# A mixture-of-experts kernel: weight loads in the order in which their slots fall free, and flags and ranks read elsewhere on VectorE and ScalarE

## The chip, the cores and the metric

The kernel runs on one core of one Trainium2 chip. The metric is device time in microseconds, the median of three runs: 3032.2 us before the change, with runs from 3028.77 to 3037.52 us. Lower is better.

## The reference, cut to what matters

The reference is one block of a diffusion backbone: a token mixer (a gated DeltaNet beside a spatial gate) over 1024 latent and 256 context tokens, and then a mixture of experts over the 1024 latent tokens. The change touches the mixture of experts alone:

```python
logits = (h @ router_w + router_b).astype(jnp.float32)
top_v, top_i = lax.top_k(logits, TOP_K)            # 4 of 32 experts
...
# assignments sorted by expert into expert-pure blocks
gu = xblk @ w_gu[e] + b_gu[e]                      # 1024 x 2048, float32
gate = jnp.minimum(gu[:, ::2], SWIGLU_LIMIT)
up = jnp.clip(gu[:, 1::2], -SWIGLU_LIMIT, SWIGLU_LIMIT)
act = (up + 1.0) * gate * jax.nn.sigmoid(SWIGLU_ALPHA * gate)
return act @ w_down[e] + b_down[e]                 # 1024 x 1024, float32
```

Each of the 32 experts has 8 MB of gate and up weights and 4 MB of down weights, and all of them are read once.

## The kernel before, in words

The kernel is written with one hand-made instruction stream for each engine and semaphores between them. The mixture of experts runs over blocks of 64 rows that belong to one expert each; with these inputs there are 82 blocks. A block whose expert differs from that of the block before is called new. The table `meta` holds, for each block t, its expert (at t + E_AT) and whether it is new (at t + NEW_AT); `rank_of` holds how many experts came before; `start_of` (before the change) holds the first block of an expert. All are rows in on-chip memory, and an engine's sequencer reads a number of them into a register with `value_load`.

The weights come in chunks of 1 MB: eight gate-and-up chunks (k = 0 to 7) and four down chunks (j = 0 to 3) for an expert. A chunk passes four stages:

- SP, the queue engine, issues the load into a staging slot. There are five slots for gate and up (chunk k goes to slot k mod 5, tile `hT`, line 564) and four for down (tile `qkv`, line 568).
- ScalarE (ACT) writes the high half in 16 bits (`high_gate_up`, line 1080; `high_down`, line 1086).
- VectorE (DVE) writes the low half, which is what rounding left (`low_gate_up`, line 1594, counted by `s_glo`; `low_down`, line 1599, counted by `s_dlo`). After that the slot is free.
- TensorE (PE) multiplies the block with both halves (`gate_up`, lines 2074 to 2076; `down`, lines 2091 to 2093), chunk by chunk. The halves are kept on chip once, so that the blocks of one expert share them and the next expert's chunk k can be split only when PE has done chunk k of the last block of the old one.

For a block that isn't new, DVE raises `s_glo` and `s_dlo` itself, by 8 and 4, so that the counts follow the block number.

All engines run a loop over t. In turn t, PE does `gate_up(t + 1)`, the turns of rows, and `down(t)`. DVE and ACT prepare the gate and up chunks of block t + 2 if it is new: four before the clamped SwiGLU of block t + 1 and four behind it when block t isn't new, two before and six behind when it is. DVE reads the sums of block t + 1 (`read_gate_up`, lines 1632 and 1633, which frees the sums for PE's next block and is counted by `s_gr`) and does `swiglu` (lines 1639 to 1645; ACT does the sigmoid in the middle, line 1112). GpSimd (POOL) makes the low half of the activation (line 763), gathers rows and adds the results.

SP's order before is: for each t, the down chunks of block t, then the gate and up chunks 0 to 7 of block t + 2, each behind a wait for its slot:

```python
for k in range(GK):
    if k >= GS:
        sp.wait_ge(s_glo, t * GK + (k + 1 - GS))
    elif k + GS < GK:
        sp.wait_ge(s_glo, first * GK + (k + GS + 1))
    else:
        sp.wait_ge(s_glo, first * GK + (k + 1))
    gate_up_chunk(e, k)
```

So chunk 0 waits for chunk 5 of the old expert, chunks 1 and 2 for 6 and 7, and chunks 3 and 4, whose slots were free before, stand behind them in the queue.

Of the kernel before, what the change touches and what calls it, by code (L numbers as in the profile page):

```python
# [40 lines left out]
NB = 100  # L41
# [71 lines left out]
def hybrid_block(nc, x, c, ctx_in, c_ctx, w_ada, b_ada, norm_g, w_in, conv_w, a_log, dt_bias,  # L113
# [3 lines left out]
    with es:  # L117
# [136 lines left out]
        start_of = cols[0:1, 0:MAXB + 1].bitcast(I32)  # L254
# [245 lines left out]
        def _(sp):  # L500
# [71 lines left out]
            def load_gate_up(t):  # L572
                with sp.If(table(meta, t + NEW_AT, 1) > 0):
                    e, first = table(meta, t + E_AT, NE - 1), table(start_of, t - 1, MAXB)
                    for k in range(GK):

                        if k >= GS:
                            sp.wait_ge(s_glo, t * GK + (k + 1 - GS))
                        elif k + GS < GK:
                            sp.wait_ge(s_glo, first * GK + (k + GS + 1))  # L580
                        else:
                            sp.wait_ge(s_glo, first * GK + (k + 1))
                        gate_up_chunk(e, k)
                sp.sem_inc(s_idle, 1)

            def load_down(t):
                with sp.If(table(meta, t + NEW_AT, 1) > 0):
                    e, first = table(meta, t + E_AT, NE - 1), table(start_of, t - 1, MAXB)
# [21 lines left out]
            load_gate_up(1)  # L610
            load_gate_up(2)
# [177 lines left out]
        def _(act):  # L789
# [399 lines left out]
            with act.Fori(1, MAXB) as t:  # L1189
                with act.If(t <= nprev):  # L1190
                    new0 = flag(t)
                    new1, r1 = flag(t + 1), rank_before(t + 1)
                    new2, r2 = flag(t + 2), rank_before(t + 2)
# [4 lines left out]
                    next_gate_up(t + 2, new2 > new0, r2, PAIR)  # L1198
                    copy_xT(t + 2)
# [23 lines left out]
        def _(dve):  # L1223
# [305 lines left out]
            expert_f, new_f, rank_f, start_f = (meta_f[:, i * NB:(i + 1) * NB] for i in range(4))  # L1529
# [5 lines left out]
            link(dve.tensor_copy(start_f, ps[0:1, 4, 256:256 + NB]))  # L1535
            link(dve.tensor_copy(rank_of, rank_f))
            link(dve.tensor_copy(start_of, start_f[:, 0:MAXB + 1]))
# [67 lines left out]
            def next_gate_up(t, wanted, part, old=0):  # L1605
                with dve.If(wanted):
                    r = rank_before(t)
# [7 lines left out]
            def next_down(t):  # L1615
                with dve.If(flag(t) > 0):
                    r = rank_before(t)
# [38 lines left out]
            new = flag(1)  # L1656
            next_gate_up(1, new > 0, range(4), 4)
# [4 lines left out]
            next_gate_up(1, new > 0, LAST, 4)  # L1662
            for j in range(DK):
                low_down(0, j)
            new = flag(2)
            next_gate_up(2, new > 0, range(4), 4)
            read_gate_up(1)
            swiglu(1)
            next_gate_up(2, new > 0, LAST, 4)
# [12 lines left out]

# [14 lines left out]
        def _(pe):  # L1697
# [316 lines left out]
            pe.matmul(ps[0:1, 4, 256:256 + NB], startf, active, start=True, stop=True).then_inc(s_cnt, 1)  # L2014
# [132 lines left out]
```

## Time and profile before

| | |
|---|---|
| median of 3 runs | 3032.2 us (3028.77 to 3037.52) |
| the profiled execution | 3041.98 us, of which the span of the profile is 3039.1 us |
| mixture of experts, first to last reading of a block's sums by DVE | 1215.1 to 2971.3 us |
| TensorE busy | 2647.0 us (87% of the span) |
| VectorE busy | 1814.0 us (60%) |
| ScalarE busy | 1539.8 us (51%) |
| moved by DMA | 536.83 MB, 177 GB/s over the span |

Busy shares are means over stages with different limits. What matters is which wait ends last in the stretch that the change touches, and that is read from the rows below: when an engine's instruction started, how long it was idle before it, and what ended that idle time.

### The profile page before, as it was taken

To read this page: it belongs to the slowest core of one execution; us is meant where nothing else is said; L and a number is where in the kernel's file an instruction comes from. 1 tells how busy PE (TensorE), PEld (TensorE's weight loads), DVE (VectorE), ACT (ScalarE), POOL (GpSimd) and SP (SyncE) were. 2 spreads that over 40 slices of the span, in tenths; PEclk is the share of its full clock that TensorE was granted. 3 is DMA by queue.
4 is the path that set the end of the run, shared out by engine and by line. 5 is a ranking of instruction groups with operands and counts; after the bars stand their busy time and mean duration, and the time that the engine had idled before them with its cause. 6 is when DMAs were issued, how large, how long until landed. Compare 5 with 4: busy or idle time off the path is not lost. (4 is left out here: it accounts for less than half of the span.)

```text
span 3039.1 us, 133413 instructions
## 1 busy us (share of the span) xinstructions
PE 2647.0 (87%) x55749; PEld 2281.9 (75%) x55749; DVE 1814.0 (60%) x2083; ACT 1539.8 (51%) x1822; POOL 779.4 (26%) x572
## 2 busy tenths in 40 slices
PE   8999988989898895799879998788999988789963
PEld 2444547878888444799879998788999988789862
DVE  2353974454544466667697628878173567773884
ACT  3423534333333434566685526766273566763773
POOL 1211004454452011122222312223122213222212
PEclk9999998999999996999999999999999999999986
DMA  9400000000000326667697618979164568884795
GB/s 367 162 28 30 1 8 32 25 17 24 17 24 28 113 84 242 248 227 272 241 374 284 241 28 297 339 271 331 38 238 147 191 228 317 297 305 129 277 358 183
DMA packets 124465, 536.83 MB, mean 177 GB/s; under 512 B 12524, under 2 KB 13536, under 8 KB 91600
## 3 DMA queue, kind: packets, MB, share of 16 engines
q1 hardware_dynamic: 107104, 481.80, 42.1%
q0 software_dynamic: 14464, 47.79, 7.2%
q10 hardware_dynamic: 2832, 6.37, 0.6%
q8 instruction: 42, 0.69, 0.1%
q14 instruction: 23, 0.19, 0.0%
HBM read 496.99 MB, written 38.92 MB: 176 GB/s over the span
## 5 line engine op out<-in xcount | busy, mean ns | idle before, releaser
L2074 PE MATMUL ps<-qkv,weights 128*128 128x64 f16 x10496 | 971.3, 195 | 173.3 <-DVE qkv L1633 70.8
L2074 PEld LDWEIGHTS ps<-qkv,weights 128*128 128x128 f16 x10496 | 937.7, 99 | 193.0 <-issue 104.4
L2075 PE MATMUL ps<-qkv,weights 128*128 128x64 f16 x10496 | 970.7, 195 | 9.0 <-issue 7.9
L2076 PE MATMUL ps<-qkv,weights 128*128 128x64 f16 x10496 | 970.6, 195 | 6.0 <-issue 4.7
L2075 PEld LDWEIGHTS ps<-qkv,weights 128*128 128x128 f16 x10496 | 938.5, 99 | 10.1 <-issue 10.1
L2076 PEld LDWEIGHTS ps<-qkv,weights 128*128 128x128 f16 x10496 | 938.8, 99 | 7.0 <-issue 6.9
L1594 DVE SCALAR_TENSOR_TENSOR weights<-hT,weights 128x2048 f16<-128x2048 f32 x256 | 601.0, 2402 | 220.8 <-ACT weights L1080 209.0
L1080 ACT ACTIVATE weights<-hT 128x2048 f16<-128x2048 f32 x256 | 520.6, 2087 | 90.5 <-DMA hT<-in_w_gu_dram 86.8
L2091 PE MATMUL ps<-qkv,weights 128*128 128x64 f16 x5248 | 477.0, 193 | 13.1 <-DVE weights L1599 11.3
L2092 PE MATMUL ps<-qkv,weights 128*128 128x64 f16 x5248 | 476.9, 193 | 2.6 <-issue 2.4
L2093 PE MATMUL ps<-qkv,weights 128*128 128x64 f16 x5248 | 476.9, 193 | 0.1
L2091 PEld LDWEIGHTS ps<-qkv,weights 128*128 128x128 f16 x5248 | 461.6, 98 | 17.7 <-DVE weights L1599 13.4
L2092 PEld LDWEIGHTS ps<-qkv,weights 128*128 128x128 f16 x5248 | 461.4, 98 | 2.9 <-issue 1.1
L2093 PEld LDWEIGHTS ps<-qkv,weights 128*128 128x128 f16 x5248 | 461.2, 98 | 2.7 <-issue 2.0
L1599 DVE SCALAR_TENSOR_TENSOR weights<-qkv,weights 128x2048 f16<-128x2048 f32 x128 | 305.8, 2448 | 98.1 <-issue 86.8
L763 POOL TENSOR_TENSOR qkv<-qkv 128x512 f16<-128x512 f32 x82 | 143.6, 1751 | 839.7 <-ACT qkv L1117 839.7
L1858 PE MATMUL ps<-weights 128*128 128x128 f32 x1920 | 246.0, 289 | 7.1 <-ACT weights L996 5.4
L1086 ACT ACTIVATE weights<-qkv 128x2048 f16<-128x2048 f32 x128 | 236.1, 1903 | 24.9 <-DMA qkv<-in_w_down_dram 16.5
L1858 PEld LDWEIGHTS ps<-weights 128*128 128x128 f32 x1920 | 235.9, 201 | 14.2 <-ACT weights L996 8.7
L1104 ACT ACTIVATE qkv<-ps 128x1024 f16<-128x1024 f16 x83 | 84.9, 1023 | 296.4 <-PE ps L2062 292.5
L750 POOL DMA_INDIRECT qkv<-h_scratch,idx x84 | 113.8, 1355 | 441.2 <-PE ps L2062 339.0
L1632 DVE TENSOR_TENSOR qkv<-ps,same 128x512 f32<-128x512 f32 x82 | 56.2, 686 | 273.8 <-PE ps L2076 273.8
(357 smaller groups left out, 4071.6 us busy)
## 6 DMA issues: line engine op xcount, KB each, us to landing
hT<-in_w_gu_dram SPq DMA_DIRECT2D x256, 1024.0 KB
qkv<-in_w_down_dram SPq DMA_DIRECT2D x128, 1024.0 KB
weights<-in_w_ada_dram SPq DMA_DIRECT2D x12, 2048.0 KB, 17.8
qkv<-in_w_in_dram SPq DMA_DIRECT2D x4, 2048.0 KB, 7.7
hT<-decay_rows SPq DMA_DIRECT2D x20, 256.0 KB, 3.3
hT<-beta_rows SPq DMA_DIRECT2D x20, 256.0 KB, 4.0
qkv<-in_x_dram ACTq DMA_DIRECT2D x8, 512.0 KB, 6.5
weights<-in_w_in_dram SPq DMA_DIRECT2D x2, 2048.0 KB, 15.2
```

What stands on the lines that cost most here:

```text
L763: pool.tensor_tensor(al, act_n, ah, ALU.subtract).then_inc(s_al, 1)
L1080: act.activation(ghi[k], gstage[k % GS].rearrange("p (f b) -> p b f", b=2), ACT.Copy, scale=WSCALE).then_inc(s_ghi, 1)
L1086: act.activation(dhi[j], dstage[j].rearrange("p (j n) -> p j n", j=2), ACT.Copy, scale=WSCALE).then_inc(s_dhi, 1)
L1594: dve.scalar_tensor_tensor(glo[k], gstage[k % GS].rearrange("p (f b) -> p b f", b=2), WSCALE, ghi[k], ALU.mult, ALU.subtract).then_inc(s_g ...
L1599: dve.scalar_tensor_tensor(dlo[j], dstage[j].rearrange("p (j n) -> p j n", j=2), WSCALE, dhi[j], ALU.mult, ALU.subtract).then_inc(s_dlo, 1)
L1858: last = pe.matmul(out[:, h, :], lhsT(h), rhs(h), start=True, stop=True)
L2074: pe.matmul(dst, ghi[k][:, b, c], xT[:, 0, k, :], start=first, stop=False, skip_group_check=True)
L2075: pe.matmul(dst, ghi[k][:, b, c], xT[:, 1, k, :], start=False, stop=False, skip_group_check=True)
L2076: last = pe.matmul(dst, glo[k][:, b, c], xT[:, 0, k, :], start=False, stop=end, skip_group_check=True)
L2091: pe.matmul(dst, dhi[j][:, i, c], ah[:, f, :], start=first, stop=False, skip_group_check=True)
L2092: pe.matmul(dst, dhi[j][:, i, c], al[:, f, :], start=False, stop=False, skip_group_check=True)
L2093: last = pe.matmul(dst, dlo[j][:, i, c], ah[:, f, :], start=False, stop=end, skip_group_check=True)
```

## The change

On SP, a new expert's loads are split into two groups. Right behind the own chunks 5 to 7 of an expert come chunks 3, 4, 0, 1, 2 of the following expert, each behind the wait for its slot, and right after the low halves of its down chunks come the following expert's down chunks. The table `start_of` becomes `next_of`, which holds the first block of the following expert. On DVE and ACT each turn reads each flag and rank once. DVE's `next_down`, which stood at the head of turn t for block t, stands at the foot of turn t for block t + 1. ACT reads the flag and rank of block t + 1 behind the chunks that come before `copy_xT`.

```diff
             def load_gate_up(t):
-                with sp.If(table(meta, t + NEW_AT, 1) > 0):
-                    e, first = table(meta, t + E_AT, NE - 1), table(start_of, t - 1, MAXB)
-                    for k in range(GK):
...
+                e = table(meta, t + E_AT, NE - 1)
+                for k in range(GS, GK):
+                    sp.wait_ge(s_glo, t * GK + (k - GS + 1))
+                    sp.sem_inc(s_idle, 1)
+                    gate_up_chunk(e, k)
+                sp.sem_inc(s_idle, 1)
+
+            def load_gate_up_ahead(t):
+                after = table(next_of, t, MAXB)
+                with sp.If(after <= nlast):
+                    e = table(meta, after + E_AT, NE - 1)
+                    for k in AHEAD:
+                        sp.wait_ge(s_glo, t * GK + (k + GS + 1 if k + GS < GK else k + 1))
+                        sp.sem_inc(s_idle, 1)
                         gate_up_chunk(e, k)
                 sp.sem_inc(s_idle, 1)
 
-            def load_down(t):
...
+            def load_down_ahead(t):
+                after = table(next_of, t, MAXB)
+                with sp.If(after <= nlast):
+                    e = table(meta, after + E_AT, NE - 1)
                     for j in range(DK):
-
-                        sp.wait_ge(s_dlo, first * DK + (j + 1))
+                        sp.wait_ge(s_dlo, t * DK + (j + 1))
+                        sp.sem_inc(s_idle, 1)
                         down_chunk(e, j)
                 sp.sem_inc(s_idle, 1)
 
+            AHEAD = (3, 4, 0, 1, 2)
...
             with sp.Fori(1, MAXB) as t:
                 with sp.If(t <= nprev):
-                    load_down(t)
-                    load_gate_up(t + 2)
-            load_down(nlast)
+                    with sp.If(table(meta, t + NEW_AT, 1) > 0):
+                        load_down_ahead(t)
+                    with sp.If(table(meta, t + 2 + NEW_AT, 1) > 0):
+                        load_gate_up(t + 2)
+                        load_gate_up_ahead(t + 2)
...
             with act.Fori(1, MAXB) as t:
                 with act.If(t <= nprev):
-                    new0 = flag(t)
-                    new1, r1 = flag(t + 1), rank_before(t + 1)
-                    new2, r2 = flag(t + 2), rank_before(t + 2)
+                    new2, r2, new0 = flag(t + 2), rank_before(t + 2), flag(t)
                     act.wait_ge(s_xg, t * 16 + 48)
                     act.sem_inc(s_idle, 1)
                     name_rows(t + 3)
                     next_gate_up(t + 2, new2 > 0, r2, FIRST)
                     next_gate_up(t + 2, new2 > new0, r2, PAIR)
+                    new1, r1 = flag(t + 1), rank_before(t + 1)
                     copy_xT(t + 2)
...
             with dve.Fori(1, MAXB) as t:
                 with dve.If(t <= nprev):
-                    new0, new2 = flag(t), flag(t + 2)
-                    next_down(t)
-                    next_gate_up(t + 2, new2 > 0, FIRST, 2)
-                    next_gate_up(t + 2, new2 > new0, PAIR)
+                    new2, r2 = flag(t + 2), rank_before(t + 2)
+                    next_gate_up(t + 2, new2 > 0, r2, FIRST, 2)
+                    new0 = flag(t)
+                    next_gate_up(t + 2, new2 > new0, r2, PAIR)
+                    new1, r1 = flag(t + 1), rank_before(t + 1)
                     read_gate_up(t + 1)
                     swiglu(t + 1)
-                    next_gate_up(t + 2, new2 + new0 > 1, PAIR)
-                    next_gate_up(t + 2, new2 > 0, LAST, 6)
+                    next_gate_up(t + 2, new2 + new0 > 1, r2, PAIR)
+                    next_gate_up(t + 2, new2 > 0, r2, LAST, 6)
+                    next_down(t + 1, new1, r1)
                     dve.sem_inc(s_idle, 1)
-            next_down(nlast)
```

The instructions move in three places that matter, all in DVE's loop. The first is the stretch from the last instruction of `swiglu` (the SCALAR_TENSOR_TENSOR on `qkv`) to the first low half behind it (on `weights`). These are its rows before; `wba` is the tile that holds the ranks:

```order
L1645 SCALAR_TENSOR_TENSOR qkv<-qkv 128x512
L100 REGISTER_ALU
L1606 REGISTER_ALU
L1606 COMPARE_AND_BRANCH
L1590 REGISTER_ALU
L1590 TENSOR_LOAD wba
L1590 ISA x2
L1593 ISA
L1594 SCALAR_TENSOR_TENSOR weights<-hT,weights 128x2048
```

And this is the same stretch in the changed kernel:

```order
L1656 SCALAR_TENSOR_TENSOR qkv<-qkv 128x512
L100 REGISTER_ALU
L1619 REGISTER_ALU
L1619 COMPARE_AND_BRANCH
L1606 ISA
L1607 SCALAR_TENSOR_TENSOR weights<-hT,weights 128x2048
```

The load of the rank and its register work are gone from between the two.

The second place is the head of DVE's turn, where the low halves of the down chunks (the writes of `weights` from `qkv`) stood before, behind three loads of flags (`zmask` holds `meta`) and one of a rank:

```order
L1671 COMPARE_AND_BRANCH
L1603 ISA
L1603 TENSOR_LOAD zmask
L1603 ISA x3
L1603 TENSOR_LOAD zmask
L1603 ISA x2
L1603 TENSOR_LOAD zmask
L1603 ISA x2
L1616 COMPARE_AND_BRANCH
L1590 ISA
L1590 TENSOR_LOAD wba
L1590 ISA x2
```

In the changed kernel the down chunks follow the last gate and up chunk of the turn with a branch alone, at the foot of the turn:

```order
L1607 SCALAR_TENSOR_TENSOR weights<-hT,weights 128x2048
L1619 UNCONDITIONAL_BRANCH
L1624 ISA
L1623 UNCONDITIONAL_BRANCH
L1628 COMPARE_AND_BRANCH
L1611 ISA
L1612 SCALAR_TENSOR_TENSOR weights<-qkv,weights 128x2048
```

Neither the loop's edge nor a load stands between them any more. The third place is the one in front of the reading of the sums (`ps`). Before:

```order
L1606 UNCONDITIONAL_BRANCH
L1627 ISA
L1627 TENSOR_LOAD zmask
L1627 ISA x2
L1630 ISA
L1632 ISA
L1632 TENSOR_TENSOR qkv<-ps,same 128x512
```

In the changed kernel the loads of `new1` and `r1` have joined that of the expert:

```order
L1616 ISA
L1616 TENSOR_LOAD zmask
L1616 ISA x2
L1603 ISA
L1603 TENSOR_LOAD wba
L1603 ISA x2
L1638 REGISTER_ALU
L1638 TENSOR_LOAD zmask
L1638 ISA x2
L1641 ISA
L1643 ISA
L1643 TENSOR_TENSOR qkv<-ps,same 128x512
```

So three loads stand there now in place of one.

## Rows read from the trace of the kernel before

**Rows 1.** The page, part 1: busy time, share and instructions.

```profile
PE 2647.0 (87%) x55749; PEld 2281.9 (75%) x55749; DVE 1814.0 (60%) x2083; ACT 1539.8 (51%) x1822; POOL 779.4 (26%) x572
```

**Rows 2.** Source view of L1632, the reading of sums: count, ns, starts.

```profile
L1632 DVE TENSOR_TENSOR qkv<-ps,same x82: 675/690/693, 1215.1 to 2971.3; 128x512 f32<-128x512 f32 x82
```

**Rows 3.** Timeline of DVE, two blocks that load nothing: start, us, idle before.

```profile
1749.29 0.69 DVE L1632 TENSOR_TENSOR qkv<-ps,same 128x512 f32<-128x512 f32 x1 [15.60 <-PE ps L2076]
...
1768.44 0.69 DVE L1632 TENSOR_TENSOR qkv<-ps,same 128x512 f32<-128x512 f32 x1 [15.55 <-PE ps L2076]
```

**Rows 4.** Waits of PE, 1000 to 3040 us: total us, times, longest.

```profile
PE ps L2074 <- DVE qkv L1633: 70.8, 13, 10.5
PE ps L2074 <- DVE weights L1594: 55.5, 67, 2.6
...
PE ps L2074 <- DVEq L1613: 21.0, 16, 1.6
```

**Rows 5.** Waits of PE, 1427 to 1447 us, entry of a new expert.

```profile
PE ps L2074 <- DVEq L1613: 1.2, 1, 1.2
```

**Rows 6.** Timeline of ACT, same entry (a turn earlier on).

```profile
1412.43 0.20 ACT L1108 ACTIVATE idx<-ba 64x1 uint32 x1 [2.28 <-issue]
1412.79 8.05 ACT L1080 ACTIVATE weights<-hT 128x2048 f16<-128x2048 f32 x4 [0.16 <-PE ps L2076]
```

**Rows 7.** Timeline of DVE, same entry.

```profile
1414.92 8.90 DVE L1594 SCALAR_TENSOR_TENSOR weights<-hT,weights 128x2048 f16<-128x2048 f32 x4 [10.57 <-ACT weights L1080]
...
1428.57 9.86 DVE L1594 SCALAR_TENSOR_TENSOR weights<-hT,weights 128x2048 f16<-128x2048 f32 x4 [1.31 <-ACT weights L1080]
```

**Rows 8.** Source view of L1590, a load of a rank on DVE: ns.

```profile
L1590 DVEq TENSOR_LOAD <-wba x123: 298/305/321, 1228.1 to 2960.8; - x123
```

**Rows 9.** Timeline of ACT, fourth chunk at entries behind a one-block expert.

```profile
1507.28 2.01 ACT L1080 ACTIVATE weights<-hT 128x2048 f16<-128x2048 f32 x1 [2.55 <-DMA hT<-in_w_gu_dram]
...
1899.38 2.01 ACT L1080 ACTIVATE weights<-hT 128x2048 f16<-128x2048 f32 x1 [3.15 <-DMA hT<-in_w_gu_dram]
...
2893.24 2.01 ACT L1080 ACTIVATE weights<-hT 128x2048 f16<-128x2048 f32 x1 [2.89 <-DMA hT<-in_w_gu_dram]
```

**Rows 10.** Timeline of DVE at the middle one of these entries.

```profile
1873.14 14.26 DVE L1594 SCALAR_TENSOR_TENSOR weights<-hT,weights 128x2048 f16<-128x2048 f32 x6 [1.10 <-issue]
...
1901.43 2.29 DVE L1594 SCALAR_TENSOR_TENSOR weights<-hT,weights 128x2048 f16<-128x2048 f32 x1 [2.87 <-ACT weights L1080]
1903.64 0.68 DVE L1632 TENSOR_TENSOR qkv<-ps,same 128x512 f32<-128x512 f32 x1
```

**Rows 11.** Timeline of SP, loads for that entry: chunk 0, then chunks 2 to 4.

```profile
1882.21 0.34 SPq L564 DMA_DIRECT2D hT<-in_w_gu_dram  x1
...
1887.57 1.49 SPq L564 DMA_DIRECT2D hT<-in_w_gu_dram  x3
```

**Rows 12.** Timeline of DVE, two turns that split chunks of two experts.

```profile
1539.37 0.68 DVE L1632 TENSOR_TENSOR qkv<-ps,same 128x512 f32<-128x512 f32 x1
...
1544.01 14.27 DVE L1594 SCALAR_TENSOR_TENSOR weights<-hT,weights 128x2048 f16<-128x2048 f32 x6 [1.11 <-issue]
...
1567.00 0.68 DVE L1632 TENSOR_TENSOR qkv<-ps,same 128x512 f32<-128x512 f32 x1
...
1574.88 9.86 DVE L1599 SCALAR_TENSOR_TENSOR weights<-qkv,weights 128x2048 f16<-128x2048 f32 x4 [4.35 <-issue]
...
1589.06 0.68 DVE L1632 TENSOR_TENSOR qkv<-ps,same 128x512 f32<-128x512 f32 x1
```

**Rows 13.** Timeline of ACT in the second of these turns.

```profile
1574.90 1.91 ACT L1086 ACTIVATE weights<-qkv 128x2048 f16<-128x2048 f32 x1 [1.90 <-DMA qkv<-in_w_down_dram]
...
1582.17 4.08 ACT L1080 ACTIVATE weights<-hT 128x2048 f16<-128x2048 f32 x2 [0.17 <-issue]
```

**Rows 14.** Timelines of DVE and POOL, 1374 to 1381 us.

```profile
1372.38 7.66 DVE L1594 SCALAR_TENSOR_TENSOR weights<-hT,weights 128x2048 f16<-128x2048 f32 x3
...
1376.36 1.53 POOL L763 TENSOR_TENSOR qkv<-qkv 128x512 f16<-128x512 f32 x1 [12.27 <-ACT qkv L1117]
```

More of the change, by code:

```diff
@@ L253, in hybrid_block @@
         rank_of = wba[0:1].rearrange("p a b -> p (a b)")[:, 0:NB].bitcast(I32)
-        start_of = cols[0:1, 0:MAXB + 1].bitcast(I32)
+        next_of = tri[0:1, 1, 0:NB].bitcast(I32)
         past, started = HT[0:NE, 1024:1024 + NB], HT[0:NE, 1152:1152 + NB]
@@ L609, in _ @@
                 down_chunk(e, j)
-            load_gate_up(1)
-            load_gate_up(2)
+            load_gate_up_ahead(0)
+            with sp.If(table(meta, 1 + NEW_AT, 1) > 0):
+                load_gate_up(1)
+                load_gate_up_ahead(1)
+            load_down_ahead(0)
+            with sp.If(table(meta, 2 + NEW_AT, 1) > 0):
+                load_gate_up(2)
+                load_gate_up_ahead(2)
             with sp.Fori(1, MAXB) as t:
                 with sp.If(t <= nprev):
-                    load_down(t)
-                    load_gate_up(t + 2)
-            load_down(nlast)
+                    with sp.If(table(meta, t + NEW_AT, 1) > 0):
[3 more added lines that the diff above has]
+                        load_gate_up_ahead(t + 2)
             last = table(rank_of, nlast, NE - 1)
@@ L1528, in _ @@
             dve.wait_ge(s_cnt, 4)
-            expert_f, new_f, rank_f, start_f = (meta_f[:, i * NB:(i + 1) * NB] for i in range(4))
+            expert_f, new_f, rank_f, next_f = (meta_f[:, i * NB:(i + 1) * NB] for i in range(4))
             link(dve.memset(new_f, 1.0))
@@ L1603, in flag, with next_gate_up @@
                 return dve.value_load(meta[0:1, bass.ds(t + NEW_AT, 1)], min_val=0, max_val=1)
-            def next_gate_up(t, wanted, part, old=0):
+            def next_gate_up(t, wanted, r, part, old=0):
                 with dve.If(wanted):
-                    r = rank_before(t)
                     for k in part:
@@ L1613, in next_gate_up, with next_down @@
                         dve.sem_inc(s_glo, old)
-            def next_down(t):
-                with dve.If(flag(t) > 0):
-                    r = rank_before(t)
+            def next_down(t, new, r):
+                with dve.If(new > 0):
                     for j in range(DK):
@@ L1655, in _ @@
             dve.tensor_copy(gtab, ps[0:B, 7, 0:NB]).then_inc(s_gtp, 1)
-            new = flag(1)
-            next_gate_up(1, new > 0, range(4), 4)
+            new, r = flag(1), rank_before(1)
+            next_gate_up(1, new > 0, r, range(4), 4)
             for i in range(2):
@@ L1661, in _ @@
             swiglu(0)
[L1662 removed]
+            next_gate_up(1, new > 0, r, LAST, 4)
             for j in range(DK):
                 low_down(0, j)
[L1665 to L1666 removed]
+            new2, r2 = flag(2), rank_before(2)
+            next_gate_up(2, new2 > 0, r2, range(4), 4)
             read_gate_up(1)
             swiglu(1)
[L1669 removed]
+            next_gate_up(2, new2 > 0, r2, LAST, 4)
+            next_down(1, new, r)
             with dve.Fori(1, MAXB) as t:
                 with dve.If(t <= nprev):
[L1672 to L1675 removed]
+                    new2, r2 = flag(t + 2), rank_before(t + 2)
[3 more added lines that the diff above has]
+                    new1, r1 = flag(t + 1), rank_before(t + 1)
                     read_gate_up(t + 1)
                     swiglu(t + 1)
[L1678 to L1679 removed]
+                    next_gate_up(t + 2, new2 + new0 > 1, r2, PAIR)
+                    next_gate_up(t + 2, new2 > 0, r2, LAST, 6)
+                    next_down(t + 1, new1, r1)
                     dve.sem_inc(s_idle, 1)
[L1681 removed]
             dve.wait_ge(s_g2, 2)
@@ L2013, in _ @@
             pe.matmul(ps[0:1, 4, 128:128 + NB], usedf, started, start=True, stop=True)
-            pe.matmul(ps[0:1, 4, 256:256 + NB], startf, active, start=True, stop=True).then_inc(s_cnt, 1)
+            pe.matmul(ps[0:1, 4, 256:256 + NB], endf[:], active, start=True, stop=True).then_inc(s_cnt, 1)
             pe.wait_ge(s_mixe, 1)
```

12 lines of the change are left out of this document (2 added, 10 removed).

## The prediction

> **What bounds the kernel now.** I read the page first: TensorE (PE) is busy for 87% of the span [rows 1], so it is the engine whose idle time counts. Then the pace: DVE reads the sums of 82 blocks between 1215.1 and 2971.3 us [rows 2], 21.7 us for each of 81 steps. Where nothing is loaded a step takes 1768.44 - 1749.29 = 19.15 us, and DVE sits idle for 15.6 us before it, waiting for PE [rows 3]. That is PE's own pace. 81 x (21.7 - 19.15) = about 205 us are therefore lost where experts change, and this is all that the change can touch. The third view, PE's waits, says whom PE waits for there [rows 4]: 70.8 us for DVE to read the sums (13 times), 55.5 us for single low halves (67 times), and 21.0 us, 16 times, in front of a wait that ends as DVE's last low half of a new expert ends (L1613 only passes the count on). So DVE's lateness is the bound at a change of expert. The last views show what makes DVE late, and there are three answers: sequencer work between its long instructions, ScalarE (ACT) that starts late, and loads that land late.
>
> **Term 1: entry of an expert after one of three or more blocks.** DVE splits four chunks, reads the sums, and splits four more. PE catches up with the eighth and waits 1.2 us [rows 5]. Of the 16 waits in the third line of [rows 4], 12 are of this kind. The first four low halves begin when ACT's high halves do; ACT had sat idle for 2.28 us in front of the naming of rows at 1412.43, with nothing to wait for [rows 6]. In this gap its sequencer loads five numbers; two of them now come later. Five loads, partly under the instruction before, are 2.28 to some 3.3 us, so two are 0.9 to 1.3 us; I take 1.1. DVE's four low halves take 8.9 us end to end [rows 7] and move with ACT. Behind `swiglu` DVE's own load of a rank goes too. What is seen of such a load is 0.31 us [rows 8] up to the whole gap of 1.10 us [rows 10, 12]; the load and its three register instructions come to about 0.65. Here 0.4 of it counts, because ACT's next high half ends just before [rows 7]. 1.1 + 0.4 = 1.5 covers the 1.2 of stall: 12 x 1.2 = 14.4 us. The other four of the 16 waits, up to 1.6 us, sit where a two-block expert came before; there only the 0.65 counts: 2.6 us. Bounds for term 1: 8 (0.65 each) to 20 us.
>
> **Term 2: entry behind a one-block expert.** There are six. All four first chunks stand in front of the reading of the sums, and all come as DMA lets them: ACT waits 2.55, 3.15 and 2.89 us for the fourth at the first, second and last of them [rows 9], 15.5 us over the six. At 1901.43 DVE waited 2.87 us for ACT and then read the sums at once [rows 10], with PE long waiting. The fourth chunk (k = 3) was issued third of a bunch at 1887.57, after chunk 0 at 1882.21 [rows 11], though its slot was free once DVE had done the old expert's chunk 3. The six low halves from 1873.14 [rows 10] are the old expert's chunks 2 to 7 at some 2.2 us each, so its chunk 3 is done at 1873.14 + 2 x 2.2, about 1877.6, and its chunk 4 at 1879.8. In the new order chunks 3 and 4 are issued then, before chunk 0, and chunk 3 is there when ACT has done chunk 2. Against this, chunk 0 now stands behind them; the chunks are issued 2.2 us apart (DVE's pace, 14.26 us for six [rows 10]), so it slips by some tenths, which I put at 0.4 in each entry. 15.5 - 2.4 = 13 us. Bounds: 0, if chunk 0 slips by as much as chunk 3 gains, to 16.
>
> **Term 3: turns in which DVE splits all the time.** Between 1539.37 and 1567.00 DVE has no gap but 1.11 us in front of the six low halves [rows 12], and the load of the rank is 0.65 of it. Eight such turns: 5 us. Bounds 2.5 (0.31 each) to 9. The down loads, which now come up to two blocks earlier, change nothing in such turns, since DVE doesn't wait for them; where ACT took them late, DVE was still busy.
>
> **Term 4: the turn after a one-block run, where a two-block expert must make room again.** Four such turns. DVE begins the down chunks 4.35 us after `swiglu` (loop's edge, three flags, a rank), and the sums are read 22.06 us after the reading before [rows 12]. With `next_down` at the foot of the turn about 1.0 us of the 4.35 is left. Then ACT is next: in this turn it waits 1.90 us for a down chunk and begins the next expert's chunks at 1582.17 [rows 13]. The changed queue brings the following gate chunks earlier and keeps them off the down chunks, so the 1.90 goes, and two loads of 0.55 as well. ACT's 1.9 + 1.1 = 3.0 and DVE's 3.3 agree: 3.1 x 4 = 12.5 us. Bounds: 3 (the loads alone) to 14. In the other turns with this gap of 4.35 us PE is still busy with the gate chunks, and nothing is won.
>
> **What it adds.** In front of each reading of the sums DVE's sequencer now loads three numbers in place of one, 1.3 us more. In most blocks DVE sits there for 15 us anyhow [rows 3]. Where the reading follows a low half at once, the loads run while it does, 2.3 us; I charge 0.2 us for 14 turns, 3 us. SP's extra flag loads stand between waits for DVE; queued behind them are only loads whose slots fall free later in DVE's own order, so I charge nothing; with that cover gone it is about 1 us for an entry, inside term 2's bounds.
>
> **Sum.** 14.4 + 2.6 + 13 + 5 + 12.5 - 3 = 44.5; the start of the loop and one more entry, behind a three-block expert, where the same two loads go, I put at about 3.5 together. 48 us. Against the profiled execution, 3041.98 us, that is 2994; this execution lies 10 us above the median of 3032.2, and the terms don't depend on that, so the forecast is 3032.2 - 48 = 2984 us.
>
> **A rule weighed.** One low half in three is slow in [rows 14]: three take 7.66 us in place of 3 x 2.2 = 6.6, and the load of the next turn's flags stands at that place, as does an instruction of GpSimd (POOL) from 1376.36 to 1377.89. If the loads made it slow, the change would take away another 1.0 us in each of the eight full turns, 8 us more. The Trainium skill, page "SBUF — State Buffer", section "Who interferes with whom", says that a VectorE instruction with two inputs in SBUF and a GpSimd instruction that reads SBUF share a port pair, and that the second to issue waits for the first. By that rule the slow instruction stays as it is, and the sum stays 48; by the other reading it is 56. I go by the rows' overlap with POOL, which has a wait for ACT in common and not the loads.
>
> **The rivals.** (a) Only the loads of flags pay; chunks 3 and 4 push chunk 0 back and ACT waits there. Term 2 is nothing, term 4 half: 48 - 13 - 6 = 29, 3003 us. For it: at these entries DMA is the limit for every one of the four chunks [rows 9, 10]. Against it: the queue was empty before chunk 0. (b) The flag loads were what slowed the low halves: 2976. (c) No effect within 0.3%: PE's time hides it all, as a stall that goes in one place comes back in front of the next wait. For it: PE is at 87%; against it: its waits for DVE are 70.8 + 55.5 + 21.0 = 147 us [rows 4]. 3032. (d) Slower: the three loads in front of the reading of the sums make DVE late in every block, because its sequencer can't start them while it is held by the wait for the last high half. Price 1.3 us x 81 = 105, less 48: 3089 us. It decides from 37 blocks on (48 / 1.3) in which PE waits for the reading; PE waits for it 13 times [rows 4], which makes 17 us at most.
>
> **How the numbers follow.** Forecast 0.64, (a) 0.20, (b) 0.05, (c) 0.06, (d) 0.05. The upper bounds of the terms sum to 20 + 16 + 9 + 14 = 59, and (b) adds 8: 2965; a little more where PE, once it idles less, is not slowed after its pauses: 2960. The lower bounds are 8 + 0 + 2.5 + 3 = 13.5: 3018. I give 2960 to 3017. Faster by more than 0.3% (9 us, about what a measurement of this kernel can tell from no change): the forecast, (a) and (b), 0.89; same 0.06; slower 0.05.
>
> **What would show it.** Term 1: PE's third wait in [rows 4] falls from 21.0 to below 8 us, and ACT's gap of 2.28 to about 1.1. Term 2: ACT's fourth chunk follows the third with no wait, and readings of sums at the six entries come 3 us earlier after the one before. Term 3: the gap of 1.11 becomes about 0.5. Term 4: the 4.35 becomes about 1, and 22.06 about 19. The sum: PE's wait for the reading falls from 70.8 to some 40 us. Wrong it would be if chunk 0's wait on ACT grows, or if the reading of the sums begins a microsecond or more behind the last low half.

## The result, and the profile after

The changed kernel takes 3011.8 us (median of 4 runs, 3008.94 to 3015.93) against 3032.3 us. The ratio is 0.9932, with a 95% interval of 0.9912 to 0.9952: 20.5 us faster, somewhere between 15 and 27. The sign and the mechanism of the largest gain were forecast; the size, 48 us, was more than twice too large.

The first thing to settle is what to compare with. Part 1 of the page of the changed kernel answers to [rows 1]:

```profile
PE 2639.4 (88%) x55749; PEld 2282.0 (76%) x55749; DVE 1806.4 (60%) x2083; ACT 1534.1 (51%) x1822; POOL 746.9 (25%) x572
```

Its busy times are nearly those of before; it is the idle time that changed. The source view of L1643, the reading of the sums (it was L1632), answers to [rows 2]:

```profile
L1643 DVE TENSOR_TENSOR qkv<-ps,same x82: 676/691/693, 1211.4 to 2941.7; 128x512 f32<-128x512 f32 x82
```

From the first to the last reading it takes 1730.3 us, against 1756.2 us in [rows 2]. But two blocks that load nothing now lie 18.80 us apart, not 19.15 [rows 3] (timeline of DVE):

```profile
1737.72 0.69 DVE L1643 TENSOR_TENSOR qkv<-ps,same 128x512 f32<-128x512 f32 x1 [15.19 <-PE ps L2088]
...
1756.52 0.69 DVE L1643 TENSOR_TENSOR qkv<-ps,same 128x512 f32<-128x512 f32 x1 [15.22 <-PE ps L2088]
```

TensorE's instructions are the same in both kernels, so I had the kernel of before profiled again (x4 below). It shows 18.77 us there and 1746.6 us from first to last reading: the slower pace belonged to the one execution that the rows of before come from. Against this second profile, called *before again*, the change gains 1746.6 - 1730.3 = 16.3 us in the mixture of experts, and all comparisons below are with it. Each profile is one execution, and that of before again is the shortest of its eleven (3025.72 us, median 3032.61); what stands behind the last reading also takes 70.1 us in the changed kernel and 66.0 in before again. So the steps tell where time went, and the medians how much. I number the blocks 0 to 81; a step is the start of one reading of the sums less the start of the reading before it.

Where the forecast looked for the gain, PE's waits (1000 to 3040 us) show little of it:

```profile
PE ps L2086 <- DVE qkv L1644: 77.3, 19, 9.6
...
PE ps L2086 <- DVEq L1625: 14.7, 21, 1.6
```

The wait for the reading did not fall from 70.8 to 40 us; it rose to 77.3 (68.9 in before again). Summed by kind of step, the change and the forecast compare as follows (us, the change less before again; the kinds are the blocks whose reading ends the step):

| kind of step | forecast | measured |
|---|---|---|
| entry behind a one-block expert: the four first chunks of its follower stand in front of the reading (14, 32, 38, 60, 66, 78) | term 2: -13 | -0.9 |
| full turn that ends the run (16, 68, 80), and the same behind a single one-block expert (33, 39, 61) | charged +3 in all | +14.6 and +6.4 |
| the turn that makes room behind it (17, 34, 40, 62) | term 4: -12.5 | -5.4 |
| all other steps | terms 1 and 3, the loop's start: -25.5 | -31.0 |
| sum | -48 | -16.3 |

Term 3 stands whole in the row of all other steps. Eight turns of the trace of before have six low halves in a row behind 1.1 us of `issue`, which fits the count in term 3. Five of them are steps 16, 68, 80, 32 and 78, so some 3 us of its 5 belong in the rows above; in the other three (35, 50, 63) DVE then waited 1.79 us for PE, so they were not full.

**An ordinary entry** went as forecast, and a little better. ACT's gap in front of the naming of rows is 1.09 us, where it was 2.28 [rows 6] (timeline of ACT), and DVE's turn there looks like this (timeline of DVE):

```profile
1406.01 0.20 ACT L1122 ACTIVATE idx<-ba 64x1 uint32 x1 [1.09 <-issue]
```

```profile
1417.20 0.68 DVE L1643 TENSOR_TENSOR qkv<-ps,same 128x512 f32<-128x512 f32 x1
...
1421.62 9.88 DVE L1607 SCALAR_TENSOR_TENSOR weights<-hT,weights 128x2048 f16<-128x2048 f32 x4 [0.89 <-ACT weights L1094]
1435.13 0.69 DVE L1643 TENSOR_TENSOR qkv<-ps,same 128x512 f32<-128x512 f32 x1 [3.62 <-issue]
```

PE's wait of 1.2 us [rows 5] is gone at these entries. The second reading starts 3.62 us after the last low half for no wait that the profile shows (`issue`): the loop's edge and the loads of DVE's sequencer lie there. Here that costs nothing: PE still has the turns of rows and the down matmuls to do before it needs the sums' place, and with two of the loads moved behind the reading (x5, x12) the three steps of such an entry sum to the same 56.5 us.

**A full turn** is where the change loses. Between 1529 and 1582 us (two of the turns of [rows 12]), DVE's timeline now reads:

```profile
1532.90 6.70 DVE L1607 SCALAR_TENSOR_TENSOR weights<-hT,weights 128x2048 f16<-128x2048 f32 x3 [0.42 <-DVE qkv L1656]
1541.62 2.29 DVE L1607 SCALAR_TENSOR_TENSOR weights<-hT,weights 128x2048 f16<-128x2048 f32 x1 [2.02 <-ACT weights L1094]
1544.11 4.71 DVE L1607 SCALAR_TENSOR_TENSOR weights<-hT,weights 128x2048 f16<-128x2048 f32 x2 [0.20 <-ACT weights L1094]
1550.42 8.90 DVE L1612 SCALAR_TENSOR_TENSOR weights<-qkv,weights 128x2048 f16<-128x2048 f32 x4 [1.60 <-ACT weights L1100]
1561.75 0.69 DVE L1643 TENSOR_TENSOR qkv<-ps,same 128x512 f32<-128x512 f32 x1 [2.43 <-issue]
...
1566.33 9.86 DVE L1612 SCALAR_TENSOR_TENSOR weights<-qkv,weights 128x2048 f16<-128x2048 f32 x4 [1.04 <-DVEq L1625]
1576.12 4.48 DVE L1607 SCALAR_TENSOR_TENSOR weights<-hT,weights 128x2048 f16<-128x2048 f32 x2
1581.58 0.69 DVE L1643 TENSOR_TENSOR qkv<-ps,same 128x512 f32<-128x512 f32 x1 [0.98 <-issue]
```

The gap of 1.11 became 0.42 and that of 4.35 became 1.04, as forecast. But two new gaps stand there: 2.43 us of issue in front of the reading, because the down chunks now end the turn and six loads lie between them and the reading; and 2.02 + 0.20 + 1.60 = 3.8 us in which DVE waits for ACT. ACT in turn waits for a transfer (timeline of ACT, then of SP; `hT` is a gate and up chunk, `qkv` a down chunk):

```profile
1531.26 2.07 ACT L1094 ACTIVATE weights<-hT 128x2048 f16<-128x2048 f32 x1
1539.53 2.05 ACT L1094 ACTIVATE weights<-hT 128x2048 f16<-128x2048 f32 x1 [6.20 <-DMA hT<-in_w_gu_dram]
```

```profile
1519.49 5.75 SPq L568 DMA_DIRECT2D qkv<-in_w_down_dram  x4
1527.07 2.55 SPq L564 DMA_DIRECT2D hT<-in_w_gu_dram  x2
```

It waits for chunk 5. SP issues that at 1527.07, right behind four down loads that the old order issued only after all gate and up chunks of that turn (at 1549.57 us in the trace of before). The windows view of this stretch tells why another order can help little:

```profile
1529.00:1561.80 32.80, 22.73 (x600) 21.32 (x600) 25.90 (x18) 19.92 (x16) 5.40 (x3) 0.90 1.02 405
```

DMA is full (the last two columns are its busy share, 1.02, and what it moved, 405 GB/s). An expert is 12 loads of 1024 KB, 12.6 MB, or 31 us at that rate, and a full turn of DVE in which nothing is late is 27.5 us (steps 15, 67 and 79). Over the whole first run of one-block experts (steps 14 to 17) the share is 0.96, over the second (66 to 69) 0.94, and over the last (78 to 81), behind which no expert is loaded, 0.77. So I take the transfers for the bound in the first two. The Trainium skill ("DMA: Bandwidth & Descriptors", section "Where 436 GB/s comes from") puts the fabric's ceiling at 435 GB/s and the limit of HBM for one core, which it says binds such loads, at some 358; the measured 405 lies above the second, so here the measurement decides, and just under the first.

All stretches with a one-block expert together (steps 14 to 17, 32 to 34, 38 to 40, 60 to 62, 66 to 69, 78 to 81) last 548.4 us in before again and 558.4 us in the changed kernel. The shortest of all runs below is 543.1 us (x11). What the change gains, it gains outside of them.

### The profile page after: what moved, and what is told of

It reads as the page before. It is cut to its first block and busy times, and to the rows that moved or that the text cites. A ratio compares the mean times of both kernels' runs of the same rounds, so it can differ in the third digit from the quotient of the medians.

```text
span 3011.8 us, 134075 instructions
## 1 busy us (share of the span) xinstructions
PE 2639.4 (88%) x55749; PEld 2282.0 (76%) x55749; DVE 1806.4 (60%) x2083; ACT 1534.1 (51%) x1822; POOL 746.9 (25%) x572
## 5 line engine op out<-in xcount | busy, mean ns | idle before, releaser
L2086 PE MATMUL ps<-qkv,weights 128*128 128x64 f16 x10496 | 972.8, 196 | 157.2 <-DVE qkv L1644 77.3
L777 POOL TENSOR_TENSOR qkv<-qkv 128x512 f16<-128x512 f32 x82 | 133.6, 1629 | 867.5 <-ACT qkv L1131 867.5
L1612 DVE SCALAR_TENSOR_TENSOR weights<-qkv,weights 128x2048 f16<-128x2048 f32 x128 | 303.3, 2430 | 30.7 <-DVEq L1625 21.8
L1643 DVE TENSOR_TENSOR qkv<-ps,same 128x512 f32<-128x512 f32 x82 | 56.5, 689 | 335.7 <-PE ps L2088 261.0
## 6 DMA issues: line engine op xcount, KB each, us to landing
weights<-in_w_in_dram SPq DMA_DIRECT2D x2, 2048.0 KB, 14.7
```

Of the source, the lines that this page charges most:

```text
L777: pool.tensor_tensor(al, act_n, ah, ALU.subtract).then_inc(s_al, 1)
L1612: dve.scalar_tensor_tensor(dlo[j], dstage[j].rearrange("p (j n) -> p j n", j=2), WSCALE, dhi[j], ALU.mult, ALU.subtract).then_inc(s_dlo, 1)
L2086: pe.matmul(dst, ghi[k][:, b, c], xT[:, 0, k, :], start=first, stop=False, skip_group_check=True)
```

## The experiments

All times are medians, each beside runs of the kernel before on the same chip; the ratio to these is what counts. The reason I started from: the loads on DVE and ACT bring the whole gain; the new order of SP's queue brings none, since a transfer that is moved forward pushes another back; and six turns pay for loads in front of the reading. The rival is the forecast's: the queue is worth 13 us and more. In each diff the base is the changed kernel unless it is said otherwise.

**x1: SP's new queue alone.** DVE and ACT as before the change, SP as in it.

```diff
-                    new2, r2, new0 = flag(t + 2), rank_before(t + 2), flag(t)
+                    new0 = flag(t)
+                    new1, r1 = flag(t + 1), rank_before(t + 1)
+                    new2, r2 = flag(t + 2), rank_before(t + 2)
...
-                    next_down(t + 1, new1, r1)
```

> SP loads in the new order, DVE and ACT as before the change. Theory: the new order gains at most 4 us over the six entries behind one-block experts and loses about 4 us at each of the three places where two one-block experts follow each other, because four down loads now stand in front of the own chunk 5 in SP's queue: 11 us lost, so 3032 to 3042 us, and ACT waits 4 to 6 us for a gate-and-up chunk there. Rival (the forecast's second term): the new order alone is worth 13 us, 3019 us.

Measured: 3041.5 us, ratio 1.0030 (1.0018 to 1.0042). Slower, as the theory had it. ACT's wait for chunk 5 is there (timeline of ACT):

```profile
1552.30 2.08 ACT L1094 ACTIVATE weights<-hT 128x2048 f16<-128x2048 f32 x1 [5.21 <-DMA hT<-in_w_gu_dram]
```

**x2: the loads on DVE and ACT alone.** SP's queue as before.

```diff
-            def load_gate_up_ahead(t):
...
+            def load_down(t):
+                with sp.If(table(meta, t + NEW_AT, 1) > 0):
```

> DVE and ACT as in the change, SP's queue as before. Theory: the loads' new places are worth 1.5 us at twelve entries and 3 us at four turns, and cost 2.4 us in front of the reading of the sums at six turns; with the loss in the queue gone too the kernel comes out at or below the full change, 3000 to 3012 us. Rival (the queue brought the gain): 3022 us or more.

Measured: 3010.8 us, ratio 0.9927 (0.9911 to 0.9943), the same as the full change. The theory held: beside the new loads the queue's part of the change is worth nothing that can be measured (the intervals leave some 8 us either way).

**x3: down loads behind the own chunks 5 to 7.**

```diff
-                    with sp.If(table(meta, t + NEW_AT, 1) > 0):
-                        load_down_ahead(t)
                     with sp.If(table(meta, t + 2 + NEW_AT, 1) > 0):
                         load_gate_up(t + 2)
+                    with sp.If(table(meta, t + NEW_AT, 1) > 0):
+                        load_down_ahead(t)
+                    with sp.If(table(meta, t + 2 + NEW_AT, 1) > 0):
                         load_gate_up_ahead(t + 2)
```

> The full change, but the following expert's down loads stand behind the own chunks 5 to 7 of block t + 2 in SP's queue. Theory: ACT's wait of 6.2 us for chunk 5 at three places goes, the readings of the sums come 3.8 us earlier at each: 3000 us. Rival (PE or the loads in front of the reading take it back): 3012 us.

Measured: 3043.4 us, ratio 1.0038 (1.0026 to 1.0051). The wait for chunk 5 went (2.80 us are left, in front of the last own chunk), but the four down loads now stand in front of the next expert's first chunk, and ACT waits there instead:

```profile
1894.05 2.02 ACT L1095 ACTIVATE weights<-hT 128x2048 f16<-128x2048 f32 x1 [16.68 <-DMA hT<-in_w_gu_dram]
```

Neither the theory nor its rival had this; it is the same effect in a worse place.

**x4: the kernel of before, again.**

> The kernel of before, unchanged. Its trace showed TensorE pausing about 0.3 us inside the stream of gate matmuls and 0.1 us inside that of down matmuls, 14.7 us in sum, where the changed kernel shows none though TensorE's instructions are the same. Theory: the pauses belong to the program as built, and come again at the same places: 19.15 us for a block that loads nothing. Rival: they belonged to that one execution: 18.8 us, and a trace some 10 us shorter.

Measured: 3032.6 us, ratio 1.0001 (0.9990 to 1.0012). The rival was right, the pauses are gone (timeline of DVE, against [rows 3]):

```profile
1748.28 0.69 DVE L1632 TENSOR_TENSOR qkv<-ps,same 128x512 f32<-128x512 f32 x1 [15.17 <-PE ps L2076]
1767.05 0.69 DVE L1632 TENSOR_TENSOR qkv<-ps,same 128x512 f32<-128x512 f32 x1 [15.17 <-PE ps L2076]
```

The source view of L1632 answers to [rows 2]:

```profile
L1632 DVE TENSOR_TENSOR qkv<-ps,same x82: 674/690/693, 1210.9 to 2957.5; 128x512 f32<-128x512 f32 x82
```

**x5: new1 and r1 loaded behind the reading.**

```diff
-                    new1, r1 = flag(t + 1), rank_before(t + 1)
                     read_gate_up(t + 1)
+                    new1, r1 = flag(t + 1), rank_before(t + 1)
                     swiglu(t + 1)
```

> The full change, but DVE loads new1 and r1 right behind the reading of the sums instead of in front of it. Theory: at six turns (a one-block expert ended, no gate chunks in front of the reading) DVE's sequencer spends 2.43 us on loads between the last low half of the down chunks and the reading; two of the six loads, 1.3 us, then run while the reading does: 6 x 1.3 = 8 us, 3004 us, and the gap of 2.43 becomes about 1.1. Rival (another wait stands behind it): the gap shrinks and the time stays, 3012 us.

Measured: 3002.5 us, ratio 0.9903 (0.9887 to 0.9920), 9 us less than the full change, as the theory had it. The two intervals still touch; x2 and x12, which differ by the same edit, lie clear of each other. The gap of 2.43 became 1.01 (timeline of DVE):

```profile
1568.91 0.69 DVE L1643 TENSOR_TENSOR qkv<-ps,same 128x512 f32<-128x512 f32 x1 [1.01 <-issue]
```

**x6: the next expert's chunks in the order 3, 0, 1, 2, 4.** Chunk 4 isn't needed before the reading.

```diff
-            AHEAD = (3, 4, 0, 1, 2)
+            AHEAD = (3, 0, 1, 2, 4)
```

> The full change with the following expert's chunks in the order 3, 0, 1, 2, 4. Theory: chunk 4 is needed only behind the reading of the sums; ahead of chunks 0 to 2 it makes each of them land one chunk (2.5 us) later, and ACT now waits for chunk 2 in place of chunk 3 at the six entries behind one-block experts. Without it these waits fall by about 2 us each: 12 us, 3000 us. Rival (DMA is the limit for the four chunks in any order, or the waits are worth little): 3012 us.

Measured: 3003.4 us, ratio 0.9902 (0.9887 to 0.9917), nearer to the theory, though the interval touches that of the full change. The six entries fall from -0.9 to -14.9 us: term 2 had the right place and nearly the right price, but not with chunk 4 ahead of chunks 0 to 2.

**x7: down loads and own chunks interleaved where blocks t, t + 1 and t + 2 are all new.**

```diff
+            def load_between(t):
...
+                for part in (0, 5, 6, 1, 7, 2, 3):
```

> The full change, but where blocks t, t + 1 and t + 2 are all new, SP issues the following expert's down chunks 0, 1, 2, 3 and the own chunks 5, 6, 7 of block t + 2 in the order down 0, 5, 6, down 1, 7, down 2, down 3. Theory: ACT's wait of 6.2 us for chunk 5 goes at three places, as it did with the down loads behind all own chunks, but no load of the expert after is pushed back: 3 x 3 = 9 us, 3003 us. Rival (DMA is full in these turns and the wait only moves): 3012 us.

Measured: 3013.8 us, ratio 0.9942 (0.9927 to 0.9956). The rival held. Steps 16, 68 and 80 fall from +14.6 to +2.9 us, but the turns behind rise from -5.4 to +3.6: the wait moved to the next expert's down chunks (timeline of ACT):

```profile
1567.63 1.91 ACT L1119 ACTIVATE weights<-qkv 128x2048 f16<-128x2048 f32 x1 [3.19 <-DMA qkv<-in_w_down_dram]
```

**x8: flags and ranks kept in registers from turn to turn.** In each turn DVE loads three numbers: two behind the reading, and the expert inside `swiglu`.

```diff
-                    new2, r2 = flag(t + 2), rank_before(t + 2)
+                    new2, r2, new0 = kept("n2"), kept("r2"), kept("n0")
...
+                    new3, r3 = flag(t + 3), rank_before(t + 3)
+                    e2 = swiglu(t + 1, lambda: expert(t + 2))
...
+                    keep(n0=new1, n1=new2, r1=r2, n2=new3, r2=r3, e1=e2)
```

> The full change, but DVE loads in each turn only the flag and rank of block t + 3 and the expert of block t + 2, behind the reading of the sums, and keeps the others in registers from turn to turn. Theory: all of the 2.43 us at six turns goes, and some 1 us at the four turns behind them: 14.6 + 4 = 19 us, 2993 us. Rival: the loads were only part of what holds DVE there (ACT or PE is next), 3004 us.

Measured: 3019.8 us, ratio 0.9952 (0.9936 to 0.9967). By the ratios this is 6 us slower than the full change, though the intervals overlap; that it is no faster, neither side expected. The gap in front of the reading is gone (steps 33, 39 and 61: +0.2), but a new one stands inside `swiglu` (timeline of DVE):

```profile
1422.42 0.69 DVE L1655 SCALAR_TENSOR_TENSOR qkv<-qkv 128x512 f32<-128x512 f32 x1
1423.93 0.69 DVE L1659 SCALAR_TENSOR_TENSOR qkv<-qkv 128x512 f32<-128x512 f32 x1 [0.81 <-DVE qkv L1655]
```

It comes in nearly every turn, also in those in which DVE splits without a pause; six times 0.8 us would be half of the 10.5 us by which the six entries are worse than in the full change (+9.6 against -0.9). That it is, was not tried, and the rest stays open.

**x9: x5 and x6 together.**

```diff
-            AHEAD = (3, 4, 0, 1, 2)
+            AHEAD = (3, 0, 1, 2, 4)
...
-                    new1, r1 = flag(t + 1), rank_before(t + 1)
                     read_gate_up(t + 1)
+                    new1, r1 = flag(t + 1), rank_before(t + 1)
```

> The full change with both repairs: new1 and r1 loaded behind the reading of the sums, and the following expert's chunks in the order 3, 0, 1, 2, 4. Theory: the two act in different turns (the six readings behind the end of a one-block expert, and the six entries behind one), so their 9.4 and 8.4 us add up: 2994 us. Rival (an earlier entry is given back by the transfers that follow it): 3000 us or more.

Measured: 3001.8 us, ratio 0.9904 (0.9891 to 0.9918), no better than either alone. The rival held: what the entry gains, the full turn behind it gives back, since its chunk 5 doesn't come any sooner (timeline of ACT, against 6.20 above):

```profile
1541.15 2.02 ACT L1094 ACTIVATE weights<-hT 128x2048 f16<-128x2048 f32 x1 [7.58 <-DMA hT<-in_w_gu_dram]
```

**x10: the order 0, 1, 2, 3, 4.**

```diff
-            AHEAD = (3, 4, 0, 1, 2)
+            AHEAD = (0, 1, 2, 3, 4)
```

> The full change with the following expert's chunks in their old order 0, 1, 2, 3, 4. Theory: chunk 3 stands last of the four again, as before the change, and chunks 0 to 2 no longer behind 3 and 4; the six entries cost some 4 us more in sum than in the full change, where only the last of the four has changed its name: 3013 to 3017 us. Rival (chunks 3 and 4 in front are a plain loss): 3003 us, as with the order 3, 0, 1, 2, 4.

Measured: 3041.3 us, ratio 1.0043 (1.0029 to 1.0056); both sides were wrong by 24 us and more. While SP waits for slot 0, DMA runs dry. From 1471 to 1485 us its share (the last column but one) is 0.64 here, and 0.87 in x9:

```profile
1471.00:1485.00 14.00, 13.75 (x443) 13.55 (x440) 12.99 (x12) 10.37 (x7) 2.42 (x1) 1.00 0.64 236
```

```profile
1471.00:1485.00 14.00, 13.75 (x443) 13.55 (x440) 13.00 (x12) 10.37 (x7) 2.42 (x1) 1.00 0.87 309
```

This alone is not the loss. With the old queue the same place has a share of 0.64 too (x2, 1470.30 to 1484.30 us), and x2 loses nothing by it. But there SP has four down loads to issue next (at 1503.33 us), and DMA's share in the 35 us behind is 0.98. In x10 those loads had gone out earlier, at 1443.29 us, SP waits for slot 0 of the following expert, and DMA runs dry a second time (windows of x10, then of x2):

```profile
1509.00:1518.00 9.00, 9.00 (x237) 9.00 (x235) 8.09 (x6) 9.00 (x8) 0.47 (x1) 0.73 0.25 88
```

```profile
1484.30:1519.30 35.00, 25.17 (x775) 24.84 (x771) 26.33 (x16) 24.82 (x21) 8.64 (x5) 0.90 0.98 368
```

I take this second pause for the loss; no run fills it alone. It fits that ACT waits 8.86 us for chunk 5 of the expert after:

```profile
1547.30 2.01 ACT L1094 ACTIVATE weights<-hT 128x2048 f16<-128x2048 f32 x1 [8.86 <-DMA hT<-in_w_gu_dram]
```

**x11: both repairs, the interleaving, and the next down chunks before the gate chunks behind them.**

```diff
...
+                    with sp.If(both > 2):
+                        load_between(t)
+                        load_down_ahead(t + 1)
...
```

> Both repairs, and where blocks t, t + 1 and t + 2 are all new SP issues down 0, own 5, 6, down 1, own 7, down 2, 3 and then the down chunks of the expert after, before the gate chunks of that expert's follower. Theory: ACT's wait for chunk 5 goes at three places, worth 3 us each as the interleaving alone showed, and the down chunks no longer come late in the turns behind, which had taken it back: 2994 - 9 = 2985 us. Rival (DMA is full over the whole stretch): 2994 us or more.

Measured: 2998.6 us, ratio 0.9903 (0.9888 to 0.9918). The rival held again. Steps 16, 68 and 80 are at +0.7 us, and the wait stands one expert later, where a gate chunk comes 10.65 us late:

```profile
1597.35 2.02 ACT L1115 ACTIVATE weights<-hT 128x2048 f16<-128x2048 f32 x1 [10.65 <-DMA hT<-in_w_gu_dram]
```

**x12: x5 with SP's old queue.** The edit of x5 in the kernel of x2.

```diff
-                    new1, r1 = flag(t + 1), rank_before(t + 1)
                     read_gate_up(t + 1)
+                    new1, r1 = flag(t + 1), rank_before(t + 1)
```

> SP's queue as before the change, DVE and ACT as in the change, but new1 and r1 loaded behind the reading of the sums. Theory: the new queue is worth nothing in sum, since in the runs of one-block experts the transfers fill the time whatever their order; with the old queue the same repair gives the same time as with the new one, 3000 to 3005 us. Rival (the new order pays once DVE is out of the way): 3008 us or more.

Measured: 2996.3 us, ratio 0.9881 (0.9863 to 0.9899), the lowest ratio of all, though its interval overlaps those of x5, x6, x9 and x11. The theory held, with a time 4 us under the 3000 that it gave: the loads' places are worth 1.2%, and no queue that was tried adds to them.

The steps of the profiled executions, summed by kind (us, less before again, each cell rounded by itself), show the same thing as a ledger:

| steps | full | x1 | x2 | x5 | x6 | x9 | x7 | x11 | x12 |
|---|---|---|---|---|---|---|---|---|---|
| 14, 32, 38, 60, 66, 78 | -0.9 | -1.1 | 5.0 | 0.7 | -14.9 | -8.4 | 2.2 | -8.0 | 5.8 |
| 16, 68, 80 | 14.6 | 5.5 | 8.6 | 6.1 | 15.3 | 14.6 | 2.9 | 0.7 | 5.6 |
| 33, 39, 61 | 6.4 | 0.0 | 6.4 | 2.2 | 6.5 | 2.1 | 6.4 | 2.1 | 2.2 |
| 17, 34, 40, 62 | -5.4 | 3.8 | -8.1 | -4.6 | -0.8 | -1.0 | 3.6 | 4.5 | -11.0 |
| all others | -31.0 | -0.5 | -32.8 | -35.1 | -31.2 | -33.7 | -24.7 | -25.6 | -33.7 |
| sum | -16.3 | 7.7 | -20.9 | -30.7 | -25.2 | -26.5 | -9.6 | -26.3 | -31.0 |

In the first row the two profiles of the unchanged kernel differ by 3.0 us, and in the last but one by 6.0, so single cells are read to a few us only. The row of all others needs no queue: it is there with the old one (x2, x12) and absent without the loads (x1).

## Why the prediction was wrong in size

The time lies inside the stated range, near its upper end, but partly by luck: too much gain in terms 2 and 4 and too little cost in "What it adds" are offset in part by a larger gain at the ordinary entries, and the sum of the lower bounds holds no cost at all.

**Term 1 (ordinary entries)** was right, and a little small. Terms 1 and 3 and the loop's start were to give 25.5 us and gave 31.0; the loop's start (steps 1 to 3) brought 0.4 of it. At the entry shown above the three steps to 1473.66 sum to 56.46 us; the same three of before again sum to 58.2, so 1.7 us in place of 1.2. PE's wait on L1625 is gone between 1300 and 1460 us, where three experts of three blocks each begin. That it fell only from 21.0 to 14.7 us, not below 8, has two sources. Seven waits of 1.6 us are left, six of them behind a two-block expert; the prediction counted four such waits where the trace of before has six, and gave them 0.65 us each. The rest are waits of 0.2 to 0.3 us in blocks that load nothing, whose steps stay at 18.77 us. How much of the 1.7 us comes from ACT's loads and how much from DVE's was not tried: every run moves both.

**Term 2 (entry behind a one-block expert)** failed as rival (a) had it: 13 us forecast, 0.9 measured, and 1.1 with the queue alone (x1). The step that fell is "chunk 0 now stands behind them ... so it slips by some tenths". Chunk 0 did not slip alone; chunks 0, 1 and 2 each came later, and ACT waits for the last of them where it had waited for chunk 3 [rows 9]. That ACT's wait for chunk 0 grows was one of the prediction's two signs of being wrong; at the middle entry it grew from 1.50 to 3.47 us (timeline of ACT, before, then in the changed kernel from chunk 0 on):

```profile
1887.13 2.06 ACT L1080 ACTIVATE weights<-hT 128x2048 f16<-128x2048 f32 x1 [1.50 <-DMA hT<-in_w_gu_dram]
```

```profile
1873.60 2.07 ACT L1094 ACTIVATE weights<-hT 128x2048 f16<-128x2048 f32 x1 [3.47 <-DMA hT<-in_w_gu_dram]
1876.07 2.13 ACT L1094 ACTIVATE weights<-hT 128x2048 f16<-128x2048 f32 x1 [0.40 <-DMA hT<-in_w_gu_dram]
1880.81 3.95 ACT L1094 ACTIVATE weights<-hT 128x2048 f16<-128x2048 f32 x2 [2.61 <-DMA hT<-in_w_gu_dram]
```

The four waits sum to 7.5 us before and 6.5 us after. x6 shows that chunk 4 was the one too many.

**"The down loads ... change nothing in such turns"** was the second step to fall. They stand in one queue in front of chunk 5, and ACT waits 6.20 us for it. x1 has 5.5 us of this loss without any of the loads; the full change less x2 gives 14.6 - 8.6 = 6.0.

**"What it adds"** was charged 3 us and cost 15 (8.6 + 6.4 in x2, where the queue is the old one). I had asked for the cover of a low half in front of the reading. I had not asked what stands there once `next_down` is at the foot: in the six turns behind a one-block expert there is no gate chunk in front of the reading, so the loop's edge and six loads lie bare, 2.43 us. The row that would have shown it is the 4.35 us of [rows 12]: the change doesn't remove these loads, it moves them from in front of the down chunks to behind them. The prediction's other sign of being wrong, a reading that begins a microsecond or more behind the last low half, came too; rival (d) had the mechanism, with six turns in place of 81.

**Term 4** gave 5.4 of 12.5 us. The 4.35 did become 1.04, but 0.98 us of loads stand in front of the next reading too, and the queue takes its share: with the old one (x2) the same turns give 8.1 us, and 11.0 in x12.

**Rival (b)** did not come. The three low halves that took 7.66 us [rows 14] take 7.66 us still, with POOL's instruction inside them (timeline of DVE, then of POOL). But DVE still loads flags behind them, so it is x8 that decides: there no load is left at this place, and one of the four low halves still takes 3.25 us beside POOL's instruction (the last two lines):

```profile
1367.39 7.66 DVE L1607 SCALAR_TENSOR_TENSOR weights<-hT,weights 128x2048 f16<-128x2048 f32 x3
```

```profile
1371.75 1.15 POOL L777 TENSOR_TENSOR qkv<-qkv 128x512 f16<-128x512 f32 x1 [10.05 <-ACT qkv L1131]
```

```profile
1374.86 3.25 DVE L1607 SCALAR_TENSOR_TENSOR weights<-hT,weights 128x2048 f16<-128x2048 f32 x1
```

```profile
1374.34 1.63 POOL L777 TENSOR_TENSOR qkv<-qkv 128x512 f16<-128x512 f32 x1 [10.06 <-ACT qkv L1131]
```

The rule of the Trainium skill ("SBUF — State Buffer", "Who interferes with whom") agrees with this: by it the slow one stays.

What stays open: part of x8's loss; ACT's share and DVE's in the gain; and whether any order of the queue is better than the old one. Each of the orders tried moved the wait and none removed it, as 31 us of transfers in a turn of 27.5 would have it; that transfers set the pace there is read from DMA's share and not from a run that changes them.

## What to carry to other kernels

Before reordering loads, compare the transfer time of one unit of work with the compute time of its turn: 12.6 MB at 405 GB/s against 27.5 us says that in these turns an order can do little but shift a wait. When work moves from the head of a loop to its foot, list what the loop's edge now separates it from, for each kind of turn apart; scalar loads that a long instruction covered in most turns lie bare in the few where that instruction is absent. Put such loads behind an instruction that always runs (x5: two loads, 9 us), and look in the trace for where the next gap opens (x8: 0.81 us inside `swiglu`).

## What the runs showed of the hardware that I had not expected

The same program ran its blocks at two paces: 19.15 us in the profiled execution of before, 18.77 us in its second one, with TensorE's instructions unchanged and the granted clock at 1.00 (the 2.4 GHz level) in that stretch in both profiles. What made the difference stays open. The two profiles of the one kernel differ by 9.6 us between the first and the last reading, about half of the change's effect; the third of a microsecond in each block that loads nothing is part of that. The traces of the changed kernel and of the other eleven show 18.77 us, whatever their code. A row of a steady stretch should be compared in both traces first, before any other difference is read.
